# Fourier branch on sums and differences of mirror tokens, folded by VectorE as it empties the transposes' bank

## Chip, cores and metric

The kernel runs on all 8 cores of one Trainium2 chip. Each core computes one half (2048 tokens) of one of four sequences. The metric is device time in microseconds of the slowest core.

## What is computed

One encoder block. `h` is the modulated RMSNorm of `x`. Branch A is neighbourhood attention on a 64 x 64 grid. Branch B takes the real part of a 2-D DFT over all 4096 positions and the 128 channels of each of 4 groups, so every core needs all 4096 tokens of its sequence for it. Then come gates, an output projection and an MLP.

```python
h = _rmsnorm(x, norm1_w[l]) * (1.0 + scale1) + shift1
z = h @ w_in[l] + b_in[l]
q, k, v, u, g_a, g_b = jnp.split(z, split_pts, axis=-1)
y_na = _neighbourhood_attention(q, k, v, rpb[l]) @ w_na_out[l]
y_fn = _fourier_mix(u) @ w_fn_out[l] + b_fn_out[l]
merged = jax.nn.sigmoid(g_a) * y_na + jax.nn.sigmoid(g_b) * y_fn
x = x + gate1 * (merged @ w_o[l])
h2 = _rmsnorm(x, norm2_w[l]) * (1.0 + scale2) + shift2
x = x + gate2 * (jnp.square(jax.nn.relu(h2 @ w_mlp_in[l])) @ w_mlp_out[l])
```

## The kernel before

Every engine runs a program written out by hand; semaphores alone tie the engines together, and each engine works strictly in its written order.

**Opening (0 to about 74 us).** SyncE loads the first x tiles (`x_in`, L1158), GpSimd's queue loads the first four column blocks of `w_ada` (L1053) and then the q, k, v weights (L1055, L1060), each cast from f32 to bf16 on the way. The shift and scale of the first norm come from M = 1 matmuls (L399).

**Phase A (to about 183 us).** The list `phase_a_steps` orders projections `P`, x tiles (`S` square, `L` rsqrt, `D` scaling in `scale_x`, L823) and transposes `B`. Eight `w` steps make the Fourier weight `Wup` (w_in's u columns times the channel DFT), one `b` step its bias row; VectorE copies each out of PSUM (L876, L878).

**Attention (about 183 to 382 us).** There are 128 items (16 row pairs `lp` x 8 heads). Items go in pairs: at the even item TensorE writes the next pair's scores (L470), ScalarE takes the exponential of all of them at once (L735), VectorE multiplies by the bias table (`probs`, L906 and L912), and TensorE multiplies by V (L571) in each item. Only one score buffer exists, so the next scores wait for the exponential. The Fourier branch is spread over the items as "fillers" by the table `filler()`:

- In each of 8 cycles `M` of 11 items, two tiles of 128 own tokens and two tiles of the core's other half are handled. `T` transposes the other half's scaled tiles (L497), in two halves of 4 channel blocks, and VectorE applies scale and shift per channel while it empties the bank (L947, four instructions of 128x256 for each half). `V` multiplies by `Wup` (L509, 8 matmuls of 512 columns) for each of `h` = 0 (own tokens, taken from `hT_own` with a stride of 16 tokens) and `h` = 1 (the other half). ScalarE empties it to `Vb` (L747).
- `X` is the first DFT step over rows, two matmuls of 512 columns (L516, L517), emptied by VectorE (x = 0, L957) or ScalarE (x = 1, L752). SyncE writes the result to a scratch in HBM (`rows_out`, L1173).
- `S`, `L`, `D` prepare the coming other-half tiles in cycles 0 to 5 (L678, L682, L823). `m` computes further modulation blocks. `F` folds the rows of `w_fn_out` by VectorE (L968), from item 73 on, each third item; its two DMAs (L1181, L1182) are issued behind `rows_out` on SyncE.
- From item 102 on, `Z` is the second DFT step, 4 matmuls of 128 columns (L534); ScalarE empties partitions 64 to 127 (L760), then VectorE partitions 0 to 64 (L965), one behind the other.

All of these (but S, L, D, F) share three PSUM banks, given out in rotation: `spare_free` makes TensorE wait until the bank's content of three fillers ago has been emptied.

**The rest (382 us on)** is merging with gates, output projection and MLP; TensorE does not wait there.

## Time and profile before

| | |
|---|---|
| median of 3 runs | 1055.92 us (1055.33 to 1057.68) |
| profiled execution, its time | 1056.18 us |
| profiled execution, span of the slowest core (core 5) | 1054.6 us |
| spans of the 8 cores | 1043.5 to 1054.6 us |
| granted clock of core 5, mean | 0.977 |
| PE, DVE, ACT, POOL busy | 92%, 45%, 38%, 20% |

Times are counted from the first instruction of core 5. "Busy" of TensorE counts the pipelined tail of matmuls too, so 92% is not the peak rate. The averages hide the stages: after 382 us TensorE is always busy, and it is in the attention stage that four units share the work.

### The profile page before, as it was taken

To read this page: it belongs to the slowest core of one execution; us is meant where nothing else is said; L and a number is where in the kernel's file an instruction comes from. 1 tells how busy PE (TensorE), PEld (TensorE's weight loads), DVE (VectorE), ACT (ScalarE), POOL (GpSimd) and SP (SyncE) were. 2 spreads that over 40 slices of the span, in tenths; PEclk is the share of its full clock that TensorE was granted. 3 is DMA by queue.
4 is the path that set the end of the run, shared out by engine and by line. 5 is a ranking of instruction groups with operands and counts; after the bars stand their busy time and mean duration, and the time that the engine had idled before them with its cause. 6 is when DMAs were issued, how large, how long until landed. Compare 5 with 4: busy or idle time off the path is not lost.

```text
span 1054.6 us, 16388 instructions; the slowest of 8 cores (1043.5 to 1054.6 us)
## 1 busy us (share of the span) xinstructions
PE 966.9 (92%) x6032; PEld 483.1 (46%) x6032; DVE 473.8 (45%) x854; ACT 398.7 (38%) x648; POOL 212.8 (20%) x166
## 2 busy tenths in 40 slices
PE   1359998998888889999999999999999999999998
PEld 1124444565555644444444544444444444444443
DVE  1117756666666832222224753344334344334333
ACT  3147887766656822222226741111111111111110
POOL 3004234000100024434324461011501070000000
PEclk9969999999998889999999999999999999999999
DMA  9985926676585691010119771040404040000113
GB/s 177 169 160 109 198 70 163 136 138 164 89 168 156 172 140 40 21 40 21 41 64 228 267 180 61 1 80 16 145 1 80 1 120 1 1 1 21 79 62 160
DMA packets 61341, 103.85 MB, mean 98 GB/s; under 512 B 4304, under 2 KB 40272, under 8 KB 61264
## 3 DMA queue, kind: packets, MB, share of 16 engines
q0 software_dynamic: 31856, 32.25, 21.5%
q1 hardware_dynamic: 29408, 70.56, 20.9%
q8 instruction: 51, 0.84, 0.3%
q14 instruction: 26, 0.21, 0.1%
HBM read 122.45 MB, written 12.58 MB: 128 GB/s over the span
## 4 chain that ended last, share of the span: by engine, by line
PE 80%; DMA 8%; ACT 4%; DVE 3%; issue 3%; POOL 1%; another core or an unknown queue 1%; SPq 0%; DVEq 0%; ACTq 0%; POOLq 0%
PE ps_all L661 21%; PE ps_all L645 21%; PE ps_all L550 11%; PE ps_all L509 4%; PE ps_all L429 4%; DMA arena<-x 4%; DMA arena<-w_ada 3%; PE ps_all L595 3%; PE ps_all L623 3%; PE ps_all L592 3%; PE ps_all L433 3%; PE ps_all L470 2%; ACT arena L735 2%; PE ps_all L571 1%; DMA arena<-wfn_b 1%
## 5 line engine op out<-in xcount | busy, mean ns | idle before, releaser
L645 PE MATMUL ps_all<-arena 128*128 128x512 bf16 x1024 | 223.6, 379 | 0.0
L661 PE MATMUL ps_all<-arena 128*128 128x512 bf16 x1024 | 223.5, 379 | 0.0
L799 ACT ACTIVATE arena<-ps_all 128x512 f32<-128x512 f32 x128 | 76.3, 597 | 336.4 <-PE ps_all L645 334.6
L661 PEld LDWEIGHTS ps_all<-arena 128*128 128x128 bf16 x1024 | 100.0, 98 | 121.0
L645 PEld LDWEIGHTS ps_all<-arena 128*128 128x128 bf16 x1024 | 100.3, 98 | 120.2
L1033 DVE SCALAR_TENSOR_TENSOR arena<-ps_all,arena 128x512 bf16<-128x512 f32 x128 | 88.5, 692 | 138.9 <-ACT arena L799 138.9
L1049 DVE TENSOR_TENSOR arena<-ps_all,arena 128x512 f32<-128x512 f32 x128 | 88.5, 692 | 122.4 <-PE ps_all L661 122.4
L550 PE MATMUL ps_all<-arena 128*128 128x512 bf16 x512 | 118.1, 385 | 0.0
L1133 POOL TENSOR_TENSOR arena<-arena 128x1024 bf16<-128x1024 f32 x32 | 75.3, 2363 | 113.6 <-PE ps_all L661 73.4
L735 ACT ACTIVATE arena<-ps_all 128x1280 bf16<-128x1280 f32 (+1 forms) x64 | 77.5, 1210 | 44.9 <-PE ps_all L470 43.3
L429 PE MATMUL ps_all<-arena 128*128 128x512 bf16 (+1 forms) x288 | 71.4, 396 | 16.7 <-DMA arena<-w_in 14.9
L550 PEld LDWEIGHTS ps_all<-arena 128*128 128x128 bf16 x512 | 50.8, 99 | 62.3 <-issue 3.8
L1001 DVE TENSOR_TENSOR arena<-ps_all,arena 128x512 f32<-128x512 f32 x32 | 22.1, 692 | 123.1 <-ACT arena L776 123.1
L509 PE MATMUL ps_all<-arena 128*128 128x512 bf16 x256 | 68.1, 390 | 5.4 <-DVE arena L957 2.8
L776 ACT ACTIVATE arena<-ps_all,arena 128x512 f32<-128x512 f32 x32 | 22.0, 687 | 126.2 <-PE ps_all L595 126.2
L906 DVE TENSOR_TENSOR arena<-arena 128x1280 bf16<-128x1280 bf16 x56 | 46.1, 823 | 44.8 <-ACT arena L735 44.5
L1117 POOL TENSOR_TENSOR arena<-arena 128x512 bf16<-128x512 f32 x32 | 40.4, 1264 | 116.2 <-DVE arena L1002 116.2
L623 PE MATMUL ps_all<-arena 128*128 128x512 bf16 x256 | 56.5, 379 | 0.1
L429 PEld LDWEIGHTS ps_all<-arena 128*128 128x128 bf16 x288 | 28.8, 103 | 51.1 <-issue 27.8
L893 DVE SCALAR_TENSOR_TENSOR arena<-ps_all,arena 128x512 bf16<-128x512 f32 (+2 forms) x36 | 25.9, 720 | 42.6 <-ACT arena L725 41.4
L1089 POOL TENSOR_SCALAR arena<-arena 128x512 bf16<-128x512 f32 (+1 forms) x20 | 31.2, 1562 | 66.9 <-DVE arena L893 66.8
L571 PEld LDWEIGHTS ps_all<-arena 128*128 128x128 bf16 x624 | 34.4, 101 | 21.4 <-issue 5.6
(110 smaller groups left out, 998.6 us busy)
## 6 DMA issues: line engine op xcount, KB each, us to landing
arena<-x SPq DMA_DIRECT2D x50, 512.0 KB, 7.8
arena<-w SPq DMA_DIRECT2D x32, 512.0 KB, 3.6
arena<-w_ada POOLq DMA_DIRECT2D x12, 1024.0 KB, 12.9
arena<-w POOLq DMA_DIRECT2D x32, 256.0 KB, 8.4
out<-arena SPq DMA_DIRECT2D x16, 512.0 KB, 2.7
arena<-w_in POOLq DMA_DIRECT2D x14, 512.0 KB, 23.4
scr_rows<-arena SPq DMA_DIRECT2D x32, 128.0 KB, 2.8
arena<-scr_rows SPq DMA_DIRECT2D x16, 256.0 KB, 3.0
```

Source lines behind the costliest of these rows:

```text
L429: ins = e.matmul(out[:, 0:n], lhsT=Wqkv["qk".index(kind)][:, kc, idx * 128:(idx + 1) * 128], rhs=hts[:, kc, 0:n], start=(kc == 0), stop=(k ...
L509: ins = e.matmul(spare(key), lhsT=lhsT, rhs=Wup[:, kc, :], start=(kc == 0), stop=(kc == 7))
L550: e.matmul(bank(kb + g), lhsT=Wg[oc // 2][:, kc, oG], rhs=hT_own[:, kc, cols], start=(kc == 0), stop=(kc == 7))
L623: ins = e.matmul(pair(g % 2)[:, hc], lhsT=mT[:, oc, g * 128:(g + 1) * 128], rhs=Wo[:, oc, hc], start=(oc == 0), stop=(oc == 7))
L645: ins = e.matmul(bank(n % 4), lhsT=W1q[qt % 2][:, kc, fc * 128:(fc + 1) * 128], rhs=h2T[:, kc, tb * 512:(tb + 1) * 512], start=(kc == 0), ...
L661: ins = e.matmul(bank(4 + n % 4), lhsT=aTq[i % 2][:, fc, tl * 128:(tl + 1) * 128], rhs=W2q[qt % 2][:, fc, hc], start=(fc == 0), stop=(fc = ...
L735: e.activation(out=tmpS[i % 2][:, 0:nk], in_=PS_all[:, 0:nk], func=AF.Exp)._wait_ge(s_S, i + 1).then_inc(s_ex)
L799: e.activation(out=sqf[n % 2], in_=bank(n % 4), func=AF.Square).then_inc(s_sqf)
L906: ins = e.tensor_tensor(out=P, in0=S, in1=tab[:, 0:1280], op=ALU.mult)._wait_ge(s_ex, i + 1)
L1033: e.scalar_tensor_tensor(out=aTq[i % 2][:, fc, :], in0=bank(n % 4), scalar=0.0, in1=sqf[n % 2], op0=ALU.is_gt, op1=ALU.mult)._wait_ge(s_sq ...
L1049: e.tensor_tensor(out=acc[g][:, hc], in0=bank(4 + n % 4), in1=acc[g][:, hc], op=ALU.add).then_inc(s_ac2)
L1133: e.tensor_tensor(out=W2q[qt % 2][:, fc, :], in0=stg2[i % 2], in1=gate2_bc, op=ALU.mult).then_inc(s_w2)
```

## The change

Each tile of own tokens is paired with a tile of their mirror tokens (position 4096 - n). For the even channels of the channel DFT only the sum of a token and its mirror matters, for the odd ones only the difference. So `T` now transposes one whole mirror tile (8 transposes into one bank), and VectorE adds and subtracts it and the own tile, straight out of that bank and out of `hT_own` (stride 16 tokens), into `hsum` and `hdif`: two tensor_tensor of 128x1024. Columns of `Wup` are reordered (260 even, then 252 odd), and `V` is 8 matmuls of 260 columns from `hsum` and 8 of 252 from `hdif`, each group closed by a one-row product that adds the shift term `c_row`. The per-channel scale is now folded into the scaling of the x tiles: `scale_x` from tile 18 on is a scalar_tensor_tensor with a row `g_bc`. That row needs two broadcast loads and 16 matmuls of 512 columns in the opening. `X` is one matmul, emptied by ScalarE both times. `Z` is 5 matmuls of 64 columns, emptied by ScalarE and VectorE in turn, all 128 partitions at once. `C` and `A` are two small products made once. Cycles start two items later and `F` one item earlier. The pieces below stand in this order: the table of fillers, TensorE's `V` and `X`, VectorE's `T` and `scale_x`, SyncE's queue.

```diff
 def filler():
+        b = 4 + 11 * M
+        for t in range(2):
+            fill[b + 5 * t - 3].append(("T", M, t))
+            fill[b + 5 * t].append(("V", M, t, 0))
+            fill[b + 5 * t + 1].append(("V", M, t, 1))
+            for e in range(2):
+                fill[b + 5 * t + 4 + e].insert(0, ("X", M, t, e))
+    fill[2].append(("C",))
+    fill[5].append(("A",))
...
-        fill[73 + 3 * r].append(("F", r))
+        fill[72 + 3 * r].append(("F", r))
...
-                        lhsT = hTs[M % 2][:, kc, t * 128:(t + 1) * 128] if h == 1 else hT_own[:, kc, 2 * M + t::16]
-                        ins = e.matmul(spare(key), lhsT=lhsT, rhs=Wup[:, kc, :], start=(kc == 0), stop=(kc == 7))
+                    for kc in range(8):
+                        ins = e.matmul(spare(key)[:, cols], lhsT=(hdif if part else hsum)[t][:, kc, :],
+                                       rhs=Wup[:, kc, cols], start=(kc == 0), stop=False)
+                        if kc == 0:
+                            ins._wait_ge(s_g, 2 * (2 * M + t) + part + 1)
+                    ins = e.matmul(spare(key)[:, cols], lhsT=ones2[0:1, :], rhs=c_row[:, cols], start=False, stop=True)
...
-                    e.matmul(spare(f), lhsT=frow[0][x], rhs=Vb[2 * t], start=True, stop=False)
-                    e.matmul(spare(f), lhsT=frow[1][x], rhs=Vb[2 * t + 1], start=False, stop=True).then_inc(s_mu)
+                    ins = e.matmul(spare(f), lhsT=frow[x], rhs=Vb[t], start=True, stop=not own)
...
-                        ins = e.tensor_scalar(out=hTs[M % 2][:, kc, :], in0=tp[:, k * 256:(k + 1) * 256],
-                                              scalar1=gs1[:, kc:kc + 1], scalar2=sh1[:, kc:kc + 1], op0=ALU.mult,
-                                              op1=ALU.add)
+                    tp = spare(f).bitcast(BF16).rearrange("p (k i) -> p k i", k=8)
+                    own = hT_own[:, :, 2 * M + t::16]
+                    e.tensor_tensor(out=hsum[t], in0=tp, in1=own, op=ALU.add)._wait_ge(s_mu, END[f]).then_inc(s_g)
+                    e.tensor_tensor(out=hdif[t], in0=own, in1=tp, op=ALU.subtract).then_inc(s_g)
...
+                        e.scalar_tensor_tensor(out=xs[n % 4], in0=xin[n % 4], scalar=stat[:, n:n + 1], in1=g_bc, op0=ALU.mult,
+                                               op1=ALU.mult).then_inc(s_xs)
...
+                    e.dma_start(out=g_bc, in_=bada_d[:, 1024:2048].partition_broadcast(128)).then_inc(s_gin, 16)
+                    e.dma_start(out=n1w_bc, in_=n1row_d.partition_broadcast(128)).then_inc(s_gin, 16)
+                    e.wait_ge(s_wa[1], 16)
```

How the order of instructions moves is seen at three places. The first is VectorE in the middle of the cycles (cycle 3). Before, L906 is `probs`, L920 and L926 and L931 are attention's own, L947 and L957 empty `T` and `X`, L823 scales x:

```order
L947 TENSOR_SCALAR arena<-ps_all,arena 128x256 x4
L931 TENSOR_TENSOR arena<-ps_all,arena 128x4x128
L957 CAST arena<-ps_all 128x512
L920 RECIPROCAL arena<-ps_all 128x4
L906 TENSOR_TENSOR arena<-arena 128x1280
L926 TENSOR_TENSOR arena<-ps_all,arena 128x256
L823 TENSOR_SCALAR arena<-arena 128x1024 x2
L906 TENSOR_TENSOR arena<-arena 128x1280
L947 TENSOR_SCALAR arena<-ps_all,arena 128x256 x4
L920 RECIPROCAL arena<-ps_all 128x4
L906 TENSOR_TENSOR arena<-arena 128x1280
L926 TENSOR_TENSOR arena<-ps_all,arena 128x256
```

After the change, same place (L982 is `probs`, L996, L1002 and L1007 attention's own, L1023 and L1024 the sum and the difference, L876 scales x):

```order
L1023 TENSOR_TENSOR arena<-ps_all,arena 128x1024
L1024 TENSOR_TENSOR arena<-arena,ps_all 128x1024
L996 RECIPROCAL arena<-ps_all 128x4
L982 TENSOR_TENSOR arena<-arena 128x1280
L1002 TENSOR_TENSOR arena<-ps_all,arena 128x256
L876 SCALAR_TENSOR_TENSOR arena<-arena 128x1024 x2
L982 TENSOR_TENSOR arena<-arena 128x1280
L1007 TENSOR_TENSOR arena<-ps_all,arena 128x4x128
L996 RECIPROCAL arena<-ps_all 128x4
L982 TENSOR_TENSOR arena<-arena 128x1280
L1002 TENSOR_TENSOR arena<-ps_all,arena 128x256
L1023 TENSOR_TENSOR arena<-ps_all,arena 128x1024
```

The four short instructions for each half of `T` became two long ones for each tile, and the copy for `X` is gone.

The second is TensorE in the same cycles. Before, L470 is scores, L571 the product with V, L484 attention's transposes, L509 `V`, L516 and L517 `X`:

```order
L470 MATMUL ps_all<-arena 128x128 x10
L516 MATMUL ps_all<-arena 128x512
L517 MATMUL ps_all<-arena 128x512
L509 MATMUL ps_all<-arena 128x512 x4
L571 MATMUL ps_all<-arena 128x65 x5
L509 MATMUL ps_all<-arena 128x512 x4
L571 MATMUL ps_all<-arena 128x65 x5
L470 MATMUL ps_all<-arena 128x128 x10
L509 MATMUL ps_all<-arena 128x512 x4
L571 MATMUL ps_all<-arena 128x65 x5
L484 MATMUL ps_all<-arena 128x128 x4
L509 MATMUL ps_all<-arena 128x512 x4
```

After it, L492 is scores, L616 the product with V, L506 attention's transposes, L516 here `T`, L387 the modulation `m`, L556 `X`, L535 and L539 `V`:

```order
L492 MATMUL ps_all<-arena 128x128 x10
L516 MATMUL ps_all<-arena 128x128 x8
L387 MATMUL ps_all<-arena 128x1 x32
L616 MATMUL ps_all<-arena 128x65 x10
L492 MATMUL ps_all<-arena 128x128 x10
L556 MATMUL ps_all<-arena 128x512
L616 MATMUL ps_all<-arena 128x65 x5
L506 MATMUL ps_all<-arena 128x128 x4
L556 MATMUL ps_all<-arena 128x512
L535 MATMUL ps_all<-arena 128x260 x8
L539 MATMUL ps_all<-arena 128x260
L616 MATMUL ps_all<-arena 128x65 x5
```

`V` stands in 4 of 11 items now instead of 8, and some items have no filler of the Fourier branch.

The third is SyncE's queue at the start. Before, all x tiles follow each other (the fifth waits for `w_ada`), and the broadcast rows of the gates come behind them:

```order
L1151 DMA arena<-smalls 128x115
L1152 DMA arena<-cst 128x896
L1158 DMA arena<-x 128x1024 x18
L1164 DMA arena<-b_ada 128x1024
L1165 DMA arena<-b_ada 128x1024
```

After it, two broadcast loads stand behind the fourth x tile:

```order
L1228 DMA arena<-smalls 128x118
L1229 DMA arena<-cst 128x768
L1234 DMA arena<-x 128x1024 x4
L1238 DMA arena<-b_ada 128x1024
L1239 DMA arena<-n1row 128x1024
L1234 DMA arena<-x 128x1024 x14
L1242 DMA arena<-b_ada 128x1024
```

They are issued before the wait for `w_ada`, so they run beside its loads.

## Rows read from the trace of the kernel before

**Rows 1.** Stretches: PE, PEld, DVE, ACT, POOL busy; PEclk; DMA share; GB/s.
```profile
0.00:74.00 74.00, 22.86 (x203) 12.67 (x204) 10.59 (x30) 20.40 (x39) 8.83 (x14) 0.87 1.00 174
74.00:182.60 108.60, 103.83 (x599) 51.64 (x596) 70.56 (x132) 86.08 (x155) 40.46 (x34) 0.99 0.58 132
182.60:295.10 112.50, 100.65 (x1182) 64.29 (x1182) 73.52 (x165) 74.84 (x106) 7.80 (x9) 0.98 0.69 134
295.10:330.20 35.10, 31.70 (x328) 19.60 (x328) 22.56 (x47) 20.15 (x24) 0.00 (x0) 0.95 0.75 171
330.20:342.80 12.60, 8.73 (x129) 6.38 (x129) 8.74 (x17) 8.04 (x8) 0.00 (x0) 0.69 0.53 141
342.80:370.00 27.20, 22.54 (x352) 17.87 (x352) 21.93 (x52) 22.79 (x40) 0.00 (x0) 0.89 0.59 166
```

**Rows 2.** The chain that ended last, opening: start, length, what.
```profile
4.60 35.95 DMA arena<-w_ada
...
70.03 3.57 PE ps_all L429 x8
```

**Rows 3.** DMA of the first 80 us by queue: packets, MB, share of 16 engines.
```profile
q1 hardware_dynamic: 1728, 5.53, 23.4%
```

**Rows 4.** ScalarE's exponentials (L735): first of item 0, of item 68, and two later.
```profile
184.24 1.02 ACT L735 ACTIVATE arena<-ps_all 128x1024 bf16<-128x1024 f32 x1 [0.58 <-PE ps_all L470]
...
295.11 1.24 ACT L735 ACTIVATE arena<-ps_all 128x1280 bf16<-128x1280 f32 x1 [0.52 <-PE ps_all L470]
...
336.38 1.24 ACT L735 ACTIVATE arena<-ps_all 128x1280 bf16<-128x1280 f32 x1 [0.90 <-PE ps_all L470]
...
338.51 1.24 ACT L735 ACTIVATE arena<-ps_all 128x1280 bf16<-128x1280 f32 x1 [0.90 <-PE ps_all L470]
```

**Rows 5.** Groups by line, whole span: count, busy us, mean ns, idle before.
```profile
L509 PE MATMUL ps_all<-arena 128*128 128x512 bf16 x256 | 68.1, 390 | 5.4 <-DVE arena L957 2.8 <-DVE arena L947 1.6 <-DVE arena L845 0.7
...
L509 PEld LDWEIGHTS ps_all<-arena 128*128 128x128 bf16 x256 | 26.8, 123 | 25.4 <-issue 10.9
...
L645 PEld LDWEIGHTS ps_all<-arena 128*128 128x128 bf16 x1024 | 100.3, 98 | 120.2
...
L645 PE MATMUL ps_all<-arena 128*128 128x512 bf16 x1024 | 223.6, 379 | 0.0
...
L947 DVE TENSOR_SCALAR arena<-ps_all,arena 128x256 bf16<-128x256 bf16 x64 | 21.7, 404 | 1.3 <-PE ps_all L497 1.3
...
L957 DVE CAST arena<-ps_all 128x512 bf16<-128x512 f32 x16 | 10.9, 684 | 0.0
...
L823 DVE TENSOR_SCALAR arena<-arena 128x1024 bf16<-128x1024 f32 x34 | 25.0, 778 | 29.3 <-ACT arena L683 29.3
...
L968 DVE SCALAR_TENSOR_TENSOR arena<-arena 128x512 bf16<-128x512 f32 x8 | 6.0, 746 | 3.4 <-DMA arena<-wfn_b 3.4
...
L1023 DVE TENSOR_TENSOR arena<-ps_all,arena 128x1024 f32<-128x1024 f32 x16 | 19.6, 1225 | 25.3 <-PE ps_all L623 19.4 <-DMA arena<-x 5.9
...
L1002 DVE SCALAR_TENSOR_TENSOR arena<-ps_all,arena 128x512 f32<-128x512 f32 x32 | 23.8, 742 | 0.0
...
L760 ACT ACTIVATE arena<-ps_all 64x256 bf16<-64x256 f32 (+1 forms) x33 | 10.8, 368 | 8.9 <-PE ps_all L534 8.0 <-PE ps_all L537 0.7
...
L965 DVE CAST arena<-ps_all 65x256 bf16<-65x256 f32 (+1 forms) x33 | 12.2, 404 | 1.1 <-ACT arena L760 1.0
```

**Rows 6.** Order of time around 250 us, TensorE and VectorE.
```profile
250.19 1.06 PE L509 MATMUL ps_all<-arena 128*128 128x512 bf16 x4 [1.19 <-DVE arena L947]
...
248.68 1.36 DVE L947 TENSOR_SCALAR arena<-ps_all,arena 128x256 bf16<-128x256 bf16 x4
```

**Rows 7.** Three stretches: busy time, then the granted TensorE clock.
```profile
308.00:312.00 4.00, 2.41 (x26) 1.43 (x27) 3.55 (x7) 0.43 (x2) 0.00 (x0) 0.89 0.25 64
...
312.00:316.00 4.00, 3.97 (x38) 2.64 (x36) 2.40 (x6) 1.51 (x2) 0.00 (x0) 0.68 0.84 147
...
352.00:370.00 18.00, 13.99 (x250) 11.17 (x248) 15.76 (x39) 16.33 (x29) 0.00 (x0) 1.00 0.59 166
```

303 lines of the change are left out of this document (185 added, 118 removed).

## Prediction, made before the changed kernel was run

> **What bounds the kernel now.** I read the busy time by stretch first [rows 1]. After 382 us TensorE never waits, and the change touches nothing there, so all of it must come out of the first 382 us. There, four stretches differ. In the first 74 us the 16 DMA engines are full (share 1.00) while TensorE is busy 22.9 us; the chain says the same: 36 us of `w_ada`, and TensorE's first steady matmul is at 70.03 us, when the k weights have landed [rows 2]. In phase A (74 to 183 us) TensorE is busy 103.8 of 108.6 us. In the attention stage with its 8 cycles (183 to 330 us) TensorE is busy 132 of 148 us, VectorE 96, ScalarE 95. In the last part (330 to 370 us) the pace is set elsewhere: with no filler at all, exponentials follow each other every 2.13 us [rows 4], since scores and exponential share one buffer. No pair of items can go faster than about this floor.
>
> The period of a cycle matters most. The exponential of item 0 starts at 184.24 us, that of item 68 at 295.11 us [rows 4]: 110.9 us for 68 items, 1.63 us each, **17.9 us for a cycle of 11 items**, 6.2 cycles. The floor would be 5.5 x 2.13 = 11.7 us. The busy times of 182.6 to 295.1 us, divided by these 6.2 cycles, give for each TensorE 16.3 us, VectorE 11.9, ScalarE 12.1 [rows 1]. So TensorE is the bound, with 1.6 us of waits in each cycle. Where it waits, VectorE is late with a bank: at 250.19 us `V` waits 1.19 us until VectorE has emptied `T` [rows 6].
>
> **The change, part by part.**
>
> *TensorE's cycle.* A matmul of 512 columns takes 223.6 us / 1024 = 0.218 us in a steady row [rows 5]. A cycle has 32 of `V` and 8 of `X`: 7.0 + 1.7 us. Afterwards `V` is 2 x (9 x 260 + 9 x 252) columns; by columns, 4608 x 0.218 / 512 = 3.9 us (one-row products counted in full), and `X` is 4 matmuls, 0.9 us. Transposes, scores and V products stay. TensorE: 16.3 - 8.7 + 4.8 = 12.4 us for a cycle. Weight loads were not the limit and are not now: 98 ns or so lie beside a matmul.
>
> *VectorE's cycle.* Removed: `T`, 8 x (21.7 / 64 = 0.34) = 2.7 us; two `X` copies, 2 x 0.684 = 1.4; scaling of two x tiles, 2 x (25.0 / 34 = 0.735) = 1.5 [rows 5]. Added: four tensor_tensor of 128x1024 with one operand in PSUM. No row has it in bf16. L1023 has 1024 elements out of PSUM in f32, 1.225 us; from L957 (512 elements, 0.684) to it, 512 elements cost 0.54 us, 1.06 ns each. If bf16 halved this, it would be 0.7 us, the bound below; but L947 reads bf16 out of PSUM, 256 elements in 0.404 us, and 256 fewer than L957's 512 should be 0.413 at f32's rate. So bf16 gains nothing there, and I take 1.2 us, 4.8 for a cycle. The two scalings become scalar_tensor_tensor of 1024 f32 elements; L968 is this form at 512 elements, 0.746 us, and 512 more at the 0.54 us that separate L1023 from L957 make 1.25, so 2.5 us. VectorE: 11.9 - 5.6 + 7.3 = 13.6 us. **VectorE becomes the busiest engine of the cycle.**
>
> *ScalarE's cycle.* It loses two `Vb` copies and gains two for `X`: 12.1 as before.
>
> *What the cycle will take.* It can't be under 13.6 us, and it can't reach it either: VectorE works in order and gets its work in lumps. `T` is now one lump of 2.4 us, scaling one of 2.5, where a pair of items besides needs `probs` and attention's share, some 1.3 us. I followed 22 items with the durations above, two pairs of which are heavy on VectorE for each pair that is heavy on TensorE. A pair with a lump takes 3.7 to 3.8 us on VectorE (1.3 + 2.4), against 1.8 to 2.7 on TensorE, and there are three in each 5.5 pairs; in the pair with `V`, TensorE takes 3 us and VectorE waits for the next exponential. `probs` of the next pair can be made at most one pair ahead, so only one pair's difference is evened out. This left VectorE idle for about 2.4 us in each cycle and gave 16.0 us. I take **16.2 us, a gain of 1.7**, with 15.0 to 17.9 as bounds (13.6 plus half of the idle time; the lumps not evened out at all, 3 x 3.8 + 2.5 x 2.6 = 17.9).
>
> Now the sum, against the profiled execution's 1056.2 us:
>
> - **Opening: +3.5 us.** Two broadcast loads of 0.52 MB each, written to 128 partitions, 256 packets of 4 KB in all, run beside `w_ada` in a stretch where DMA is full. The queue of the x tiles took 23.4% of 80 us for 5.53 MB [rows 3], 18.7 us of all engines, so 1.05 MB costs 3.5 us by bytes and 2.8 by packets; everything behind, TensorE's start at 70.03 us included, moves by it. Bounds: 1.5, if part of it fits in the last microseconds before 74 us; 6.0, if the two loads move only at the stretch's mean rate of 174 GB/s [rows 1]. The 16 matmuls for the row lie in TensorE's waits for `w_ada` and cost nothing; without that cover 3.5 us (16 x 0.218) and twice that at half clock.
> - **Phase A: +0.5.** Nine copies of `Wup` and its bias are cut into three each (about +0.3 us each on VectorE), the row costs 2.6 us and four scalings 0.5 us more each: +7.3 us on VectorE, busy 70.6 of 108.6 us. TensorE hides them unless a bank comes late, hence 0.5 (0 to 3).
> - **First cycle: +1.0.** `C` (8 matmuls of 512 columns, 1.7 us) and `A` (0.9) are extra, in items with little else (0 to 2.6).
> - **Items 0 to 68: 6.2 x 1.7 = -10.5.**
> - **Items 68 to 90: -1.6.** Here there is no scaling but `F`. VectorE's 22.6 us for 22 items [rows 1] become 22.6 + 2 x (4.8 - 2.7 - 1.4) = 24.0, with 2.4 us of idle time for each cycle 28.8; but `F` waits for its DMA (3.4 us before [rows 5]) and comes one item nearer to it, so 4.7 us: 33.5 against 35.1.
> - **Items 91 to 102: 0.** There the pace is the floor of 2.13 us.
> - **`Z`: -2.2.** Before, each is emptied by ScalarE (0.368 us) and then by VectorE (0.404) [rows 5]: 2.5 in a pair put 0.9 us on ScalarE beside an exponential of 1.24, so 12.3 pairs took 27.2 us [rows 1], 2.2 each. In turn, this is half on each; down to the floor saves 0.08 to 0.2 for each pair, 1.7 with the shorter first one, and 0.5 at the end, where the last copy no longer waits for ScalarE. TensorE's extra 33 matmuls stay under the floor.
> - **Clock: +1.5.** When TensorE idles more, its clock falls: in 308 to 312 us it was busy 2.4 of 4 us and then ran at half of 2.4 GHz (mean 0.68 in the next 4 us), while at 14.0 of 18 us it kept full clock [rows 7]. With 12.4 of 16.2 us it stands between, and I allow for three such spells of 3 to 4 us, each costing 0.5.
>
> Sum: 1056.2 + 3.5 + 0.5 + 1.0 - 10.5 - 1.6 - 2.2 + 1.5 = 1048.4. The profiled execution is 0.3 above the median, so **1048**.
>
> **A read with a long stride.** VectorE reads `hT_own` with a step of 16 bf16 elements. No row shows VectorE doing so in SBUF. Nearest are TensorE's weight loads with the same step: L509's mean is 123 ns with half of them strided, against 98 for L645, so 148 for a strided one, 1.5 times as much; and VectorE's read of PSUM with a step of 8 f32 in L1002, which at 742 ns for 512 elements is no slower than L968 without steps, 746 [rows 5]. The second is the same engine and carries more weight with me. The Trainium skill's page "SBUF — State Buffer" (section "Door 1: The DMA port swizzle (why `[64,N]` ≈ `[32,N]`)") says that SBUF has lines of 16 bytes and that each access which goes to a new line pays, so that steps are free up to 8 bf16 elements. By that rule each of the four tensor_tensor would be slower here, and the kernel too; what it would make of the time is worked out as the first rival, from rows. For PSUM the same paragraph of the Trainium skill names lines of 8 bytes; for VectorE's reads, L1002's row does not bear out a price.
>
> **Rivals.**
>
> 1. *The stride costs.* At the weight load's ratio, 1.5 x 1.08 us of streaming, each tensor_tensor takes 1.75 instead of 1.2, +2.2 us on VectorE for each of the 8.2 cycles in items 0 to 90, which is nearly the whole gain: 1048 + 8.2 x 2.2 = 1066. At twice the time, +4.3: 1083. It decides from about 0.9 us more in a cycle on. For it: the weight loads. Against it: L1002. Chance 0.14.
> 2. *The lumps are not evened out*, the cycle stays near 17.5 us, and what is left is the opening against `Z`: 1048.4 + 6.2 x 1.3 + 1 = 1057. For it: at 250.19 us [rows 6] TensorE waits right behind 1.36 us of `T` already. Against: the pair ahead evens out some. Chance 0.15.
> 3. *The clock halves for long parts of the stage.* At half clock TensorE's cycle grows by 4.8 us for `V` and `X`, 0.4 us for each pair and 0.4 for `T`, to 19.8 us; for half of the time, mean 16.1 of TensorE plus VectorE's waits, about 17.8: 1060. For it: 0.69 in 330 to 343 us, where TensorE is busy 8.7 of 12.6 us [rows 1]. Against it: a slower TensorE is busier and comes back. Chance 0.08.
> 4. *Nearly all of the saved work shows*: cycles of 14.5 us, 1048.4 - 8.2 x 1.7 = 1034. It needs VectorE to idle less than 1 us in each, or the tensor_tensor at 0.7 us. Chance 0.08.
>
> My forecast, 1040 to 1054, has 0.55. **Range:** 1036 to 1067 leaves out most of case 4 and the worse half of case 1. A measurement of this kernel tells about 0.2% (2 us) from no change. Faster by more: 0.55 x 0.95 + case 4, 0.61. Within 0.2%: half of case 2 and a bit of the forecast, 0.13. Slower: 0.26.
>
> **What would show it.** Steady period of 15 to 17 us for 11 items; `hsum` and `hdif` at 1.1 to 1.3 us each (1.7 or more is rival 1); the scaling at 1.2 to 1.3; VectorE busy near 84% in items 0 to 68, with TensorE waiting for it; TensorE's first matmul with k weights at 73 to 74 us (70.0 if the broadcasts were free); `F`'s first wait of 4 us or more; `Z` pairs at 2.0 to 2.15 us; clock over 0.95 in the cycles. Wrong if a period over 17.5 or under 14.8 us shows, or if TensorE waits for scores and exponentials, not for VectorE.

## The result and the profile after

The changed kernel takes 1114.15 us (median of 4 runs, 1112.64 to 1115.31), the kernel before 1055.62 beside it: ratio 1.0556, 95% interval 1.0537 to 1.0575. It is slower by 59 us; 1048 was forecast, and 1067 was the upper end of the range. The profiled span is 1113.1 us (core 5). Where some executions of a kernel fell in the chip's slower state, its median and ratio below are of the fast ones alone.

The same stretches as in [rows 1], cut at the same events (first k weights, item 0, item 68, item 90, item 102, end of the exponentials); columns: PE, PEld, DVE, ACT, POOL busy; PEclk; DMA share; GB/s.

```profile
0.00:78.00 78.00, 29.21 (x219) 15.01 (x220) 13.73 (x36) 20.48 (x39) 8.78 (x14) 0.92 1.01 178
78.00:188.00 110.00, 103.69 (x598) 51.46 (x596) 73.24 (x150) 86.36 (x156) 40.65 (x34) 0.99 0.66 133
188.00:338.00 150.00, 113.27 (x1192) 72.73 (x1192) 101.23 (x128) 73.78 (x107) 7.81 (x9) 0.73 0.62 105
338.00:383.00 45.00, 31.46 (x337) 20.74 (x336) 31.76 (x39) 19.85 (x23) 0.00 (x0) 0.80 0.51 105
383.00:397.00 14.00, 9.01 (x128) 6.82 (x128) 8.37 (x17) 8.47 (x9) 0.00 (x0) 0.62 0.74 195
397.00:434.00 37.00, 35.67 (x414) 25.32 (x414) 19.65 (x44) 21.22 (x29) 4.38 (x5) 0.50 0.64 121
```

The third row holds most of it: the same 68 items take 148 us instead of 111. TensorE is busy for 113 of 150 us, at 0.73 of its clock, where it was busy for 101 of 112 at 0.98. The last row has the whole Z stretch at half clock (0.50, that is 1.2 GHz). The two exponentials that answer to items 0 and 68 in [rows 4]:

```profile
189.52 1.02 ACT L781 ACTIVATE arena<-ps_all 128x1024 bf16<-128x1024 f32 x1 [0.79 <-PE ps_all L492]
337.92 1.24 ACT L781 ACTIVATE arena<-ps_all 128x1280 bf16<-128x1280 f32 x1 [0.93 <-PE ps_all L492]
```

148.4 us for 68 items, 24.0 us for a cycle of 11, against 17.9. The groups that answer to [rows 5], whole span (count, busy us, mean ns, idle before):

```profile
L535 PE MATMUL ps_all<-arena 128*128 128x260 bf16 (+1 forms) x256 | 51.7, 371 | 19.2 <-DVE arena L1024 16.8
L1023 DVE TENSOR_TENSOR arena<-ps_all,arena 128x1024 bf16<-128x1024 bf16 x16 | 31.9, 1991 | 1.4 <-PE ps_all L516 1.4
L1024 DVE TENSOR_TENSOR arena<-arena,ps_all 128x1024 bf16<-128x1024 bf16 x16 | 31.7, 1982 | 0.0
L876 DVE SCALAR_TENSOR_TENSOR arena<-arena 128x1024 bf16<-128x1024 f32 x16 | 20.0, 1291 | 0.0
L1043 DVE SCALAR_TENSOR_TENSOR arena<-arena 128x512 bf16<-128x512 f32 x8 | 6.0, 744 | 1.8 <-DMA arena<-wfn_b 1.8
```

The sum (L1023) and the difference (L1024) take 1.99 and 1.98 us each, not 1.2; the scaling 1.29, as forecast. `V` (L535) waits 16.8 us for VectorE's difference. It is not alone in that. TensorE's longest waits from item 0 to item 90 (189.5 to 383 us; columns: us in total, times, longest us):

```profile
PE ps_all L535 <- DVE arena L1024: 16.8, 7, 3.5
PE ps_all L556 <- DVE arena L1024: 13.5, 5, 4.1
PE ps_all L492 <- ACT arena L781: 5.8, 12, 0.8
PE ps_all L506 <- DVE arena L1024: 5.7, 2, 3.3
PE ps_all L383 <- DVE arena L1024: 4.0, 1, 4.0
```

`X` (L556), attention's transposes (L506) and a modulation block (L383) read nothing that the difference writes. What they share with it is a PSUM bank; section 3 takes this up. The chain of waits shows one hand-over in cycle 3: start, length, what.

```profile
261.47 2.00 DVE arena L1023
263.47 1.91 DVE arena L1024
265.38 0.14 issue
265.51 1.89 PE ps_all L535 x8
267.40 0.33 PE ps_all L539
267.73 0.39 PE ps_all L616 x5
```

VectorE's 3.9 us stand whole on the chain and `V` stands behind them. Eight matmuls of 260 columns take 1.89 us there, where they take 0.86 at full clock (section 3): the granted clock from 264 to 270 us is 0.50.

**How stages are compared.** In each profiled run the starts of the 64 large exponentials of each core cut its span. The table has the median over the eight cores, in us (so rows do not add up exactly): start of item 0's exponential, then the stages up to item 68, item 90, item 102, the 62nd exponential (`Z`), and the end. The forecast's +1.5 for the clock belongs to no column. The kernels below the line are experiments that follow.

| | item 0 | 0-68 | 68-90 | 90-102 | Z | rest | span |
|---|---|---|---|---|---|---|---|
| before | 181.7 | 110.7 | 33.9 | 12.5 | 25.1 | 683.2 | 1047.7 |
| forecast change | +4.0 | -9.5 | -1.6 | 0 | -1.7 | -0.5 | |
| after | 187.2 | 148.1 | 45.1 | 12.8 | 28.1 | 686.1 | 1107.5 |
| --- | | | | | | | |
| e3 no scale row | 182.1 | 148.0 | 45.0 | 12.8 | 28.2 | 686.4 | 1103.8 |
| e4 Z columns | 185.9 | 147.9 | 45.1 | 12.8 | 26.7 | 686.7 | 1105.5 |
| e5 step 4 | 188.4 | 118.8 | 37.0 | 12.9 | 28.1 | 685.9 | 1072.6 |
| e11 step 4, T earlier | 187.6 | 111.4 | 35.4 | 12.8 | 28.1 | 685.8 | 1061.5 |
| e15 step 4, no shift row | 185.8 | 111.3 | 34.8 | 13.3 | 28.1 | 685.8 | 1058.4 |
| e16 step 4, added matmuls | 184.3 | 128.0 | 37.5 | 12.6 | 28.1 | 686.0 | 1077.3 |
| e1 unit step | 188.8 | 104.5 | 33.2 | 12.9 | 28.1 | 685.7 | 1054.2 |
| e6 runs of four | 187.0 | 103.5 | 33.3 | 12.8 | 28.1 | 685.6 | 1049.7 |
| e8 runs, added matmuls | 185.4 | 111.8 | 35.5 | 12.7 | 26.9 | 685.1 | 1056.2 |
| e7 runs, Z columns | 184.6 | 103.5 | 33.4 | 12.8 | 26.7 | 684.9 | 1045.4 |
| e9 late row loads | 184.7 | 102.2 | 32.0 | 12.8 | 26.5 | 684.1 | 1045.3 |
| e10 T earlier | 183.7 | 104.0 | 33.4 | 12.8 | 26.6 | 684.8 | 1045.6 |
| e12 e9 and e10 | 185.0 | 101.6 | 33.3 | 12.8 | 27.2 | 685.8 | 1045.3 |
| e13 rows in gate buffers | 182.4 | 102.1 | 33.2 | 12.8 | 26.3 | 685.8 | 1042.8 |
| e14 and T earlier from 2 | 184.2 | 100.6 | 34.3 | 12.9 | 26.4 | 684.1 | 1044.0 |

Each ratio is to the kernel before, run beside it: 1055.6 us beside the changed kernel, 1055.4 beside e1 to e4, 1053.6 beside e5 to e8, 1052.8 beside e9 to e12, 1052.6 beside e13 to e16. Between these groups compare ratios, not medians.

### The profile page after: what moved, and what is told of

It reads as the page before. It is cut to its first block, busy times and chain, and to the rows that moved or that the text cites. A ratio compares the mean times of both kernels' runs of the same rounds, so it can differ in the third digit from the quotient of the medians.

```text
span 1113.1 us, 16388 instructions; the slowest of 8 cores (1104.0 to 1113.1 us)
## 1 busy us (share of the span) xinstructions
PE 992.7 (89%) x6097; PEld 500.0 (45%) x6097; DVE 510.5 (46%) x817; ACT 392.3 (35%) x632; POOL 213.1 (19%) x166
## 4 chain that ended last, share of the span: by engine, by line
PE 77%; DMA 7%; DVE 7%; issue 3%; ACT 3%; POOL 1%; another core or an unknown queue 1%; SPq 0%; DVEq 0%; POOLq 0%; ACTq 0%
PE ps_all L706 20%; PE ps_all L690 20%; PE ps_all L595 10%; PE ps_all L451 5%; DMA arena<-w_in 4%; PE ps_all L535 4%; DMA arena<-x 3%; PE ps_all L637 2%; PE ps_all L640 2%; DVE arena L1024 2%; PE ps_all L455 2%; PE ps_all L492 2%; PE ps_all L616 2%; PE ps_all L668 2%; DVE arena L1023 2%
## 5 line engine op out<-in xcount | busy, mean ns | idle before, releaser
L690 PE MATMUL ps_all<-arena 128*128 128x512 bf16 x1024 | 223.6, 379 | 0.0
L706 PE MATMUL ps_all<-arena 128*128 128x512 bf16 x1024 | 223.5, 379 | 0.0
L706 PEld LDWEIGHTS ps_all<-arena 128*128 128x128 bf16 x1024 | 100.3, 98 | 120.7
L690 PEld LDWEIGHTS ps_all<-arena 128*128 128x128 bf16 x1024 | 100.1, 98 | 120.4
L595 PE MATMUL ps_all<-arena 128*128 128x512 bf16 x512 | 117.5, 383 | 0.0
L595 PEld LDWEIGHTS ps_all<-arena 128*128 128x128 bf16 x512 | 50.5, 99 | 61.6 <-issue 2.4
L982 DVE TENSOR_TENSOR arena<-arena 128x1280 bf16<-128x1280 bf16 x56 | 45.8, 818 | 50.7 <-ACT arena L781 50.7
L535 PE MATMUL ps_all<-arena 128*128 128x260 bf16 (+1 forms) x256 | 51.7, 371 | 19.2 <-DVE arena L1024 16.8
L823 ACT ACTIVATE arena<-ps_all,arena 128x512 f32<-128x512 f32 x32 | 22.0, 688 | 130.3 <-PE ps_all L640 130.3
L668 PE MATMUL ps_all<-arena 128*128 128x512 bf16 x256 | 56.4, 379 | 2.7 <-DVE arena L1098 2.7
L451 PEld LDWEIGHTS ps_all<-arena 128*128 128x128 bf16 x288 | 28.5, 103 | 51.6 <-issue 27.9
L492 PE MATMUL ps_all<-arena 64*128 64x128 bf16 x624 | 40.1, 258 | 12.3 <-ACT arena L781 9.7
L616 PE MATMUL ps_all<-arena 128*128 128x65 bf16 x624 | 46.4, 218 | 2.7 <-DVE arena L982 2.1
L535 PEld LDWEIGHTS ps_all<-arena 128*128 128x128 bf16 x256 | 30.6, 128 | 32.4 <-DVE arena L1024 18.3
## 6 DMA issues: line engine op xcount, KB each, us to landing
arena<-w_ada POOLq DMA_DIRECT2D x12, 1024.0 KB, 12.8
scr_rows<-arena SPq DMA_DIRECT2D x32, 128.0 KB, 3.4
```

The costliest lines, as they stand in the source:

```text
L451: ins = e.matmul(out[:, 0:n], lhsT=Wqkv["qk".index(kind)][:, kc, idx * 128:(idx + 1) * 128], rhs=hts[:, kc, 0:n], start=(kc == 0), stop=(k ...
L535: ins = e.matmul(spare(key)[:, cols], lhsT=(hdif if part else hsum)[t][:, kc, :], rhs=Wup[:, kc, cols], start=(kc == 0), stop=False)
L595: e.matmul(bank(kb + g), lhsT=Wg[oc // 2][:, kc, oG], rhs=hT_own[:, kc, cols], start=(kc == 0), stop=(kc == 7))
L616: ins = e.matmul(Ops[h // 4][:, h % 4, :], lhsT=Pb[it // 2 % 3][:, pos(it % 2, jj):pos(it % 2, jj) + 128], rhs=Vaug[:, c1 - jj, h, :], sta ...
L668: ins = e.matmul(pair(g % 2)[:, hc], lhsT=mT[:, oc, g * 128:(g + 1) * 128], rhs=Wo[:, oc, hc], start=(oc == 0), stop=(oc == 7))
L690: ins = e.matmul(bank(n % 4), lhsT=W1q[qt % 2][:, kc, fc * 128:(fc + 1) * 128], rhs=h2T[:, kc, tb * 512:(tb + 1) * 512], start=(kc == 0), ...
```

## The experiments

**1. The stride of the own operand.** Three kernels change only which columns of `hT_own` the sum and the difference read; the values of the Fourier branch are then not the reference's.

```diff
-                    own = hT_own[:, :, 2 * M + t::16]
+                    own = hT_own[:, :, (2 * M + t) * 128:(2 * M + t + 1) * 128]                    # e1
+                    step = (1, 2, 4, 8, 12, 14, 16, 16)[M]; own = hT_own[:, :, t:t + 127 * step + 1:step]   # e2
+                    own = hT_own[:, :, t:t + 509:4]                                                # e5
```

> The sum and the difference read 128 neighbouring own tokens (step 1) instead of every 16th, everything else as in the change; the Fourier branch then pairs other tokens than the reference. Theory A, the step alone took the gain: the two tensor_tensor fall from 1.99 to about 1.2 us, the cycle of 11 items from 24.0 us (148.4 us for 68 items) to 16 to 17, and the time from 1114 to 1050 to 1062. Theory B, the step is only part and the rest is the halved clock and banks held too long: the tensor_tensor fall to 1.2 us too, but the cycle stays above 19 us and the time at 1080 or more. Theory C, it is not the step but the bf16 operand in PSUM: the tensor_tensor stay near 2.0 us and the time at 1114.

Measured: 1060.43 us, ratio 1.0040 (1.0016 to 1.0063), 54 us less than after, and 104.5 us for 68 items. The sum:

```profile
L1023 DVE TENSOR_TENSOR arena<-ps_all,arena 128x1024 bf16<-128x1024 bf16 x16 | 10.9, 683 | 0.4 <-PE ps_all L516 0.4
```

The time fits theory A, the price does not: it is 0.68 us, where all theories had 1.2 or more.

> As the change, but the own operand's step is 1, 2, 4, 8, 12, 14, 16, 16 elements in cycles 0 to 7 (other tokens than the reference's are paired). Theory A with a line of 16 bytes: steps 1, 2 and 4 cost 1.2 us, 8 and more 2.0. Theory A with another mechanism: any step over 1 costs 2.0, or the cost grows with the step (1.2, 1.3, 1.4, 1.6 and so on). Theory C: 2.0 us in all cycles.

Measured: 1094.19 us, a single execution. Four of its sums in order of time, with steps of 1, 2, 4 and 8:

```profile
191.16 0.68 DVE L1024 TENSOR_TENSOR arena<-ps_all,arena 128x1024 bf16<-128x1024 bf16 x1
...
209.41 1.21 DVE L1024 TENSOR_TENSOR arena<-ps_all,arena 128x1024 bf16<-128x1024 bf16 x1
...
226.87 1.21 DVE L1024 TENSOR_TENSOR arena<-ps_all,arena 128x1024 bf16<-128x1024 bf16 x1
...
247.11 1.97 DVE L1024 TENSOR_TENSOR arena<-ps_all,arena 128x1024 bf16<-128x1024 bf16 x1
```

There are three prices, not two: 0.68 us at unit step, 1.21 at steps 2 and 4, 1.97 at step 8; steps 12 to 16 stay at 1.93 to 2.00. Steps 5 to 7 were not run. The price of the forecast, 1.2 us, was seen at steps 2 and 4 only. This made a direct test of the rest of the forecast possible:

> The own operand of the sum and the difference has a step of 4 in all eight cycles (four tokens' worth of other columns are used, so the Fourier branch's values are not the reference's), and a row of the earlier run had 1.21 us at this step: exactly the price that the prediction took. It asks whether the price was the prediction's only fault. Theory A, the stride was all: with the tensor_tensor at 1.21 us the cycle arithmetic holds, 68 items take 101 to 104 us, the kernel 1048 to 1056 us. Theory B, the arithmetic of the cycle was wrong as well, since VectorE's time stands in the chain and is not hidden: from 1.98 to 0.68 us (32 us of VectorE in 6.2 cycles) the 68 items went from 148.4 to 107.2 us, 1.28 us for each; 0.53 us more in each of 25 operations gives 107.2 + 17 = 124 us for 68 items, or 120 if it is one for one, and with the two cycles behind 1074 to 1081 us.

Measured: 1077.86 us (1073.59 to 1079.98), ratio 1.0225 (1.0204 to 1.0246); 118.8 us for 68 items. Theory B. Two groups of it, in the attention stage:

```profile
L1023 DVE TENSOR_TENSOR arena<-ps_all,arena 128x1024 bf16<-128x1024 bf16 x16 | 19.4, 1215 | 0.1
L876 DVE SCALAR_TENSOR_TENSOR arena<-arena 128x1024 bf16<-128x1024 f32 x13 | 16.1, 1275 | 0.0
```

Every VectorE price of the forecast is met here (1.21 and 1.28 us), and the kernel is still 30 us over 1048. By ratios, the price above 1.2 us explains 35 us of the miss of 66 (1.0556 - 1.0225), and 31 us lie in the other terms of the sum: by the table, most of it in the cycles (118.8 us against 101.2 forecast for items 0 to 68, 37.0 against 32.3 behind them), then `Z` and what follows it.

**2. The same work without the stride.** A tile now holds four neighbouring columns of the grid in each of 32 rows, and the partners' table and the rows' way to the scratch follow. The whole computation is kept.

```diff
-                    own = hT_own[:, :, 2 * M + t::16]
+                    own = hT_own.rearrange("p k (r c) -> p k r c", c=64)[:, :, :, 4 * j:4 * j + 4]
-                    e.dma_start(out=S_d[:, 2 * M + t + 16 * c::32, :],
+                    e.dma_start(out=S_d[:, 4 * (2 * M + t) + c:4 * (2 * M + t) + 4:2, :],
```

> All of the computation is kept, but a tile of 128 tokens now holds four neighbouring columns of each of the 32 rows of tokens (4j to 4j+3), not every sixteenth token: the table of partners and the rows' way to DRAM follow. VectorE's own operand comes as 32 runs of four tokens, 8 bytes each, 128 bytes apart. If each 16-byte line that is touched has its price and the runs do not hinder the double rate, a tensor_tensor takes 0.7 to 0.8 us and the kernel 1058 to 1064 us. If the double rate needs one unbroken run, 1.2 us and 1074 to 1081 us, like the run with step 4. If a break of the run costs as much as the step of 16 did, 2 us and 1110 to 1114 us.

Measured: 1056.55 us (1054.15 to 1058.50), ratio 1.0027 (1.0015 to 1.0038).

```profile
L1024 DVE TENSOR_TENSOR arena<-ps_all,arena 128x1024 bf16<-128x1024 bf16 x16 | 10.9, 683 | 0.4 <-PE ps_all L516 0.4
L1025 DVE TENSOR_TENSOR arena<-arena,ps_all 128x1024 bf16<-128x1024 bf16 x16 | 10.9, 678 | 0.0
```

Runs of 8 bytes, 128 bytes apart, cost nothing at all against one unbroken run. By ratios, 56 us came back by another order of the tokens (1.0556 - 1.0027).

**3. What the cycle hangs on.** Four kernels. In e8 (on e6) and e16 (on e5) TensorE makes four matmuls ahead of each `V` whose result is overwritten; they write `V`'s own bank and so stand behind its `spare_free`; e15 (on e5) leaves out `V`'s one-row product, so the shift is missing from the mirror tokens; e11 (on e5) and e10 (on e7, below) put `T` one item earlier. On e5 the Fourier values are not the reference's.

```diff
+                        for _ in range(4):                                                          # e8, e16
+                            e.matmul(spare(key), lhsT=ident, rhs=Wup[:, 0, :], start=True, stop=True)
-                    ins = e.matmul(spare(key)[:, cols], lhsT=ones2[0:1, :], rhs=c_row[:, cols], start=False, stop=True)   # e15
-            fill[b + 5 * t - 3].append(("T", M, t))
+            fill[b + 5 * t - (4 if M + t else 3)].append(("T", M, t))                               # e10, e11
```

> The run with runs of four, and ahead of each V, where TensorE waits for VectorE's sum, four matmuls of 512 columns whose result is thrown away: 0.86 us of TensorE each time at full clock, twice in a cycle. Theory clock (the half clock in the first cycles, 0.85 to 0.90 on average from 206 to 240 us in the run with unit steps, is what keeps them at 18.4 us while later ones take 16.6): the granted clock goes to 0.95 or more in the cycles and items 0 to 68 take 2 to 4 us less than with the runs of four alone. Theory chain (scores, exponential, sum and V in a row set the period, the clock is a by-effect): the thrown-away matmuls hide in the wait where there is one and cost where there is none, 0 to 1.7 us for each of the 8 cycles, so 2 to 10 us more.

> The run with step 4 and, ahead of each V, four matmuls of 512 columns whose result is thrown away (0.86 us each time at full clock). In the run with step 4 the sixteen V matmuls take 5.4 us of a cycle at granted clocks of 0.85 to 0.92, against 3.7 to 4.0 us at full clock, and TensorE stands idle for 3.9 us. Theory clock: the filled wait keeps the clock above 0.95, V falls to 4.0 us, the filling hides in the idle time, and the 68 items take 3 to 8 us less than 118.8. Theory chain: filling is in the way, 68 items take 4 to 9 us more.

> The run with step 4, without the one-row product of the shift in each V: four matmuls of 252 or 260 columns fewer in a cycle (the shift is missing from the mirror tokens, and the other columns are as in the run with step 4). It prices one part of TensorE's cycle that the prediction counted by columns, 0.44 us for four. Theory short matmuls: each stands alone with 0.21 us and makes the five V products behind it 0.26 instead of 0.15 us, 0.32 us in all, so 1.3 us of TensorE in a cycle, and since TensorE's work stands on the chain nearly in full (10.7 us of thrown-away matmuls cost 8.3 us in 68 items), 68 items take 6 to 9 us less than 118.8 us and the kernel 1066 to 1071 us. Theory hidden: TensorE waits 3.9 us in each cycle, so nothing on TensorE counts here: 1076 to 1079.

> The run with step 4 (1.21 us for each tensor_tensor, the price of the prediction; other columns, so the Fourier branch's values are not the reference's), with each T but the first one item earlier. Here the hand-over is longer, 2.4 us for each T. Theory hand-over: 68 items fall from 118.0 us to 108 to 114, total 1066 to 1074 us. Theory rate: 116 to 120 us and 1076 to 1080 us in total.

Measured: e8 1064.28 us (ratio 1.0115, 1.0097 to 1.0134), e16 1082.86 (1.0282, 1.0254 to 1.0309), e15 1064.20 (1.0103, 1.0082 to 1.0124), e11 1066.34 (1.0130, 1.0116 to 1.0145). One row of each kernel's slowest core follows, always from exponential 3 to exponential 25, which is four whole cycles (the columns are those of the stretches above). Before:

```profile
189.00:260.80 71.80, 64.10 (x793) 41.38 (x794) 47.42 (x109) 48.79 (x70) 3.55 (x4) 1.00 0.68 147
```

After:

```profile
195.90:289.50 93.60, 69.06 (x804) 46.80 (x803) 66.24 (x86) 48.66 (x71) 3.55 (x4) 0.75 0.59 111
```

e5, step 4:

```profile
198.50:273.60 75.10, 61.11 (x802) 42.47 (x803) 53.02 (x84) 48.54 (x72) 3.55 (x4) 0.88 0.64 138
```

e16, step 4 with the added matmuls:

```profile
191.80:273.40 81.60, 67.35 (x834) 44.63 (x833) 53.21 (x84) 48.30 (x71) 3.55 (x4) 0.91 0.63 127
```

e15, step 4 without the shift row:

```profile
196.60:266.80 70.20, 55.09 (x786) 42.23 (x787) 53.17 (x84) 47.98 (x71) 3.55 (x4) 0.90 0.67 147
```

e6, runs of four:

```profile
194.70:263.50 68.80, 57.59 (x805) 40.98 (x806) 45.12 (x84) 48.22 (x72) 3.55 (x4) 0.93 0.70 150
```

e8, runs of four with the added matmuls:

```profile
191.40:263.80 72.40, 63.73 (x835) 43.57 (x834) 45.25 (x84) 48.39 (x71) 3.55 (x4) 0.95 0.68 144
```

Divide each by four and subtract. The period is TensorE's busy time plus an idle time: before 16.0 + 1.9 = 17.9 us, e5 15.3 + 3.5 = 18.8, e16 16.8 + 3.6 = 20.4, e15 13.8 + 3.8 = 17.6, e6 14.4 + 2.8 = 17.2, e8 15.9 + 2.2 = 18.1, after 17.3 + 6.1 = 23.4. (The slowest core is not typical for e6: the median of its cores is 14.0 + 2.6 = 16.6.) On e5, work added to TensorE (e16) or taken from it (e15) moves the period by nearly its full size and leaves the idle time where it was. On e6 the added 1.7 us make 0.9. In medians over the cores and over 68 items, 10.7 us of thrown-away matmuls (12.4 times 0.86) cost 8.3 us in e8 and 9.2 in e16.

**The wait was not filled.** The expectations of e8 and e16 set out to fill it, but the kernel puts the four matmuls behind it. `spare_free` lets a filler start when the bank's content of three fillers ago has been emptied, and a bank that held `T` counts as empty only behind the difference. Two of TensorE's waits in e16 (L533 is the added matmuls, L558 is `X`, L1026 the difference):

```profile
PE ps_all L533 <- DVE arena L1026: 7.0, 5, 1.9
...
PE ps_all L558 <- DVE arena L1026: 5.6, 3, 2.5
```

In the traces of both kernels the added matmuls never start before the difference has ended. So these runs show that work behind the wait is paid for; whether work inside it would be hidden, and what a clock kept up in that way is worth, was not tested. The granted clock rose a little in both (0.88 to 0.91, 0.93 to 0.95), by less than the added work cost.

**What TensorE waits for is `T`'s bank.** `V`'s first half reads only the sum. But by the order of the fillers, 7 of the 16 `V` take over the bank of their own `T`, and in after exactly these 7 start 0.15 us behind the difference, on all cores; the other nine start at least 0.36 us behind it, and their wait, if any, ends elsewhere. `X`, attention's transposes and modulation blocks meet the same wait when their turn falls on that bank. Over 68 items TensorE is idle for 37.0 us in after, and 30.3 us of it end with the difference; in e5 14.3 of 21.1 us, in e16 14.4 of 21.4, in e6 5.9 of 14.2 (medians of the cores). So in after, e5 and e16 most of the idle time is VectorE's lump, sum and difference, during which a bank is held, and it stands in series with TensorE's work. That the bank's rotation, and not the data, sets most of it is read from the kernel and these traces; no run changes the banks alone.

e15 saved 7.5 us in 68 items, 1.2 us in a cycle, for four products that I had priced at 0.44 us together. The chain shows why, at full clock; first e1, then before, then e15:

```profile
268.02 0.86 PE ps_all L535 x8
268.88 0.21 PE ps_all L539
269.09 0.26 PE ps_all L616 x5
```

```profile
264.56 0.15 PE ps_all L571 x5
...
269.45 0.86 PE ps_all L509 x4
```

```profile
259.32 0.86 PE ps_all L535 x8
260.18 0.15 PE ps_all L615 x5
```

Eight matmuls of half the columns cost what four whole ones did (0.86 us, as counted). But the one-row product takes 0.21 us, and the five products with V behind it 0.26 instead of 0.15: 0.32 us each time. The chain is cut at the ends of matmuls, which the profile models. By their starts the same 0.1 us lies ahead of the one-row product (0.96 us from the first of the eight to it, against 0.86 to the next work in e15) and hardly any behind it. The sum is the same, and by it four products make 1.3 us.

Putting `T` one item earlier is worth 7.4 us in 68 items in e11, where a lump of VectorE is 2.4 us. TensorE's idle time that ends with the difference falls from 14.3 to 4.1 us there. The edit does two things at once: it gives VectorE more time, and it moves the banks, so that 5 `V` instead of 7 meet their own `T`'s. In e10, where the lump is 1.4 us, it gained nothing: this part fell from 5.9 to 1.5 us, but the waits for ScalarE's results grew from 4.3 to 7.2 us and those for `w_ada` from 0.7 to 4.3.

**4. Opening.** e3 leaves out the two broadcast loads, the 16 matmuls and the row they make, so that the mirror tiles lack the norm's scale.

```diff
-                    e.dma_start(out=g_bc, in_=bada_d[:, 1024:2048].partition_broadcast(128)).then_inc(s_gin, 16)
-                    e.dma_start(out=n1w_bc, in_=n1row_d.partition_broadcast(128)).then_inc(s_gin, 16)
...
-                        ins = e.matmul(bank(nb + 3), lhsT=screp[:, kc, :], rhs=wada_buf[nb][:, kc, :], start=(kc == 0),
```

> As the change, without the two broadcast loads, the 16 matmuls of 512 columns and the arithmetic that make the row of scales; the row is set to 1 instead, so the Fourier branch lacks the scale. It prices the opening. Theory 1, by my sum: the first matmul with k weights comes at about 70.3 us instead of 73.96, and the time falls by 3 to 5 us, to 1109 to 1111. Theory 2, the loads were hidden: no change within 1 us. Theory 3, the matmuls' wait for the scale blocks cost more than the loads: over 6 us.

Measured: 1109.53 us, ratio 1.0509 (1.0478 to 1.0539), 4.6 us less than after; item 0's exponential at 182.1 us, the middle of the cores, instead of 187.2 (in the slowest cores alone 188.1 and 189.5). TensorE's last long wait for the k weights ends at 68.4 us before, 72.2 after and 67.1 in e3, again the middle of the cores. So the row costs about what was forecast, 4 to 5 us. Kernels with after's opening start item 0 between 183.7 and 188.8 us, so the timed 4.6 us carry this better than item 0 does.

**5. The clock in the Z stretch.** e4 (on after) and e7 (on e6) add one matmul of 256 columns to each `Z`, into the unused half of its bank.

```diff
+                    ins = e.matmul(spare(f)[:, 256:512], lhsT=X[:, 0:128], rhs=X[:, 0:256], start=True, stop=True)
```

> As the change, with one more matmul of 256 columns in each Z filler, into columns of its bank that nobody reads (33 of them, 3.5 us of TensorE work at full clock). Theory of the clock: the stretch of Z ran at half of 2.4 GHz because the matmuls have so few columns; with the extra columns the clock comes back, a pair of items takes 2.0 to 2.3 us instead of 2.7, and the time falls by 3 to 6 us in spite of the added work. Rival: the clock is low for another reason, the extra work adds 0.27 us or (at half clock) 0.53 us to each pair, and the time rises by 3 to 6 us.

> The run with runs of four, and the extra matmul of 256 columns into the unused half of each Z bank that made the changed kernel 3.5 us faster. If the clock in the Z stretch does not hang on the cycles ahead of it, 2.5 to 4.5 us less than with the runs of four alone, the Z stretch at 24 to 26.7 us instead of 28.1. If the Z stretch's clock was low only because the cycles had left it low, no gain: within 1 us.

Measured: e4 1110.62 us, ratio 1.0520 (1.0489 to 1.0551); e7 1054.39 us (12 runs), ratio 1.0005 (0.9992 to 1.0018). The Z stretch of after, then of e4:

```profile
396.80:424.90 28.10, 27.62 (x348) 20.72 (x349) 16.74 (x37) 16.61 (x24) 0.00 (x0) 0.50 0.60 138
```

```profile
394.80:421.50 26.70, 25.31 (x375) 19.13 (x375) 16.48 (x37) 16.84 (x24) 0.00 (x0) 0.86 0.49 135
```

33 more matmuls, 1.4 us less: the clock is granted at 0.86 instead of 0.50. Here TensorE at half clock is the bound (busy 27.6 of 28.1 us), so the clock is worth more than the work. It is not all of the loss: at 0.86 the stretch is still 1.6 us longer than the 25.1 before. e7 took 2.2 us less than e6, a little under the 2.5 to 4.5 expected; its Z stretch fell from 28.1 to 26.7 us as well, so the low clock there did not hang on the cycles ahead.

**6. Towards a faster kernel.** On e7, which has the whole computation, the two broadcast loads are moved: in e9 behind x tile 11, in e13 also into the gates' buffers, which are free until 128 us, with VectorE finishing the row at projection 20; e14 is e13 with `T` earlier from the third cycle on; e12 is e9 with e10.

```diff
-                if n == 4:
-                    e.dma_start(out=g_bc, in_=bada_d[:, 1024:2048].partition_broadcast(128)).then_inc(s_gin, 16)
-                    e.dma_start(out=n1w_bc, in_=n1row_d.partition_broadcast(128)).then_inc(s_gin, 16)
+                if n == 12:
+                    e.dma_start(out=gate2_bc, in_=bada_d[:, 1024:2048].partition_broadcast(128)).then_inc(s_gin, 16)
+                    e.dma_start(out=n1w_bc, in_=n1row_d.partition_broadcast(128)).then_inc(s_gin, 16)
...
+            fill[b + 5 * t - (4 if M >= 2 else 3)].append(("T", M, t))                              # e14
```

> The run with runs of four and the extra Z columns, with the two broadcast loads of the scale row issued after x tile 11 instead of after tile 3, into buffers that are free then; VectorE empties the row's two banks where it did and adds the bias in one more operation ahead of the multiplication. It prices the opening against the run with the same cycles. If the loads' bytes were the price of the opening (the run without them started item 0 1.3 to 1.5 us earlier than the changed kernel, not 4.6): item 0's exponential 1 to 5 us earlier than in the run it is built on, total 1050 to 1053.5 us. If what the opening costs is the 16 extra matmuls and the order of w_ada's pieces, nothing: 1054 to 1055.5 us.

> The run with runs of four and the extra Z columns, with each T but the first one item earlier, four items ahead of its V instead of three; VectorE's lumps are then three items apart. Theory hand-over (the T and the V behind it stand in one chain, scores and exponential between them, so that VectorE's and TensorE's times add up): more distance lets them overlap, items 0 to 68 take 2 to 6 us less, total 1047 to 1052 us. Theory rate (TensorE's own work, exponentials and w_ada's transfer set the pace when the sum takes 0.68 us): within 1.5 us of 1054.4.

> The late loads and the earlier T together, on the run with runs of four and the extra Z columns: the sum of the two effects, since they lie in different stretches (opening and cycles). With both theories at their middle, 1047 to 1051 us; if neither holds, 1054.

> The run with late loads, but both rows now go to the two gate buffers, which are free until 128 us, and VectorE finishes the row at projection 20 instead of 15, so that it no longer waits 3.2 us for the loads at 92 us and no other load waits for it. If the broadcast loads are what the opening costs (the k weights landed up to 7 us earlier with them out of the way, and the 3.2 us took the gain back), item 0's exponential starts 2 to 4 us earlier than with the loads at the start (184.6 us, middle of the eight cores) and the kernel takes 1050 to 1053 us. If the opening's price is the 16 matmuls and the order of w_ada's pieces: 1054 to 1055.

> The run with the rows in the gate buffers, with T one item earlier from the third cycle on only. With T earlier everywhere, exponentials 14 to 35 came 2.5 us sooner and the second cycle took 3.7 us longer. If both hold one by one, 2 to 3 us less than the run with the rows in the gate buffers alone; if the second cycle's loss only moves to the third, nothing.

Measured: e9 1054.16 us, ratio 1.0015 (0.9995 to 1.0034); e10 1053.67, 1.0010 (0.9994 to 1.0025); e12 1053.73, 1.0005 (0.9990 to 1.0019): three times no difference from the kernel before. e13 1050.58, ratio 0.9977 (0.9963 to 0.9991). **e14 1049.05 us, ratio 0.9965 (0.9950 to 0.9979): faster than both kernels**, than the one before by 0.35%. Its lead over e13, 1.5 us, is no larger than the noise of the two, so the gain of 2 to 3 us expected from the earlier `T` is not shown. The gains expected of e9, e10 and e12 did not come either. e9 moved the wait: one of TensorE's waits up to 110 us (us in total, times, longest us), of e9,

```profile
PE ps_all L451 <- DVE arena L976: 3.5, 2, 3.2
```

and of e13, where the loads landed before they were needed:

```profile
PE ps_all L451 <- DMA arena<-w_in: 13.9, 3, 4.8
...
PE ps_all L451 <- DVE arena L976: 2.0, 3, 0.9
```

Item 0's start varies by up to 12 us between the cores of one run, so its median alone does not carry a difference of 1 or 2 us; the timed ratios do.

## Why the prediction was wrong, step by step

- **The stride (the step that failed first).** The forecast took 1.2 us for a tensor_tensor, with 0.7 as lower bound, and gave the stride 0.14. It weighed two rows: TensorE's strided weight loads, 1.5 times as long, and L1002's read of PSUM with a step, which cost nothing, and it gave the second more weight since it is the same engine. Measured: 1.98 us, 2.9 times the 0.68 at unit step. The row that was given more weight reads PSUM, f32 and in another form; which of these makes the difference no run shows, only that it did not carry over. The weight loads, in SBUF, did. The Trainium skill's page "SBUF — State Buffer" (section "Door 1: The DMA port swizzle (why `[64,N]` ≈ `[32,N]`)") puts a price on each access to a new line of 16 bytes. The runs agree that the price comes by then: 1.21 us at a step of 4, 1.97 at a step of 8, which is 16 bytes. The page counts steps as free up to 8 bf16 elements; here 8 already pays in full and 2 costs 1.21 instead of 0.68, and the measurement decides. Runs of four, 8 bytes each, have no price (0.68).
- **Rival 1 was the right mechanism, and its effect was too small.** Its two prices, 1.75 us and twice the streaming, enclose the measured 1.98, but it counted VectorE's extra time one for one: at 1.98 us that gives 1048 + 8.2 x 3.1 = 1073. Measured between steps 4 and 16: 3.1 us of VectorE in a cycle (0.77 times 4) made 4.6 us of period (23.4 - 18.8, from the rows of four cycles). With the longer wait the granted clock fell from 0.88 to 0.75, and TensorE's busy time grew by 2.0 us for the same work. The other 31 us of the miss are there at step 4 already.
- **"bf16 gains nothing there" was wrong.** The argument compared two operations of other forms. At unit step 1024 elements take 0.68 us, the lower bound. This error hid part of the first one: with 0.7 us the forecast would have been lower still.
- **TensorE's cycle, 12.4 us.** Two terms were mis-sized. The one-row products and what they do to their neighbours cost 1.3 us, not 0.44; and `V` runs at half clock part of the time. In e5's four cycles TensorE is busy 15.3 us in a cycle, 0.7 less than before, where 3.9 less was forecast. In e14 from exponential 14 to 36, where the clock is nearly full (0.97), TensorE is busy 14.0 us in a cycle against 16.8 before, 2.8 less (medians of the cores). So of the missing 3.2 us, 1.1 is work that was never saved (0.84 of it by the one-row products), and the rest goes with the clock.
- **VectorE's cycle, 13.6 us: right.** 53.02 us in four cycles of e5, 13.3 each.
- **What the cycle will take, 16.2 us: the step that failed next.** The forecast let VectorE set the period: 13.6 us of work and 2.4 of idle time, with TensorE's work beside it. With VectorE's price and load as forecast, e5 has a period of 18.8 us, in which VectorE is idle for 5.5 us. The forecast evened out VectorE's lumps but never asked what TensorE may not do while a lump lasts. A bank that holds `T` is not given out before the difference has ended, and 14.3 us of TensorE's idle time in 68 items of e5 end there. TensorE's idle time of 3.5 us is close to 16.2 - 12.4 = 3.8, but the forecast did not derive it; that it fits is luck.
- **"VectorE becomes the busiest engine" was wrong.** In four cycles of e5 TensorE is busy for 61.1 us and VectorE for 53.0, in after 69.1 and 66.2. VectorE's side of the comparison was right, TensorE's 12.4 was not. It was also the wrong thing to reason from: both engines' time in a hand-over stands in the period.
- **Clock: +1.5.** It was too small: for the same work TensorE is busy 16.9 us in a cycle of after and 14.0 in e6 (medians), which is 18 us in 6.2 cycles, though not all of it need stand in the period. In `Z` alone the change was +3.0 us instead of -1.7, of which 1.4 came back with the clock in e4. The granted clock stayed at 0.50 up to 433 us. The rest of the kernel, in which nothing was changed, took 2.9 us more; with the clock up again in e4's `Z` it took 686.7 us, so the clock of `Z` is not shown to be the cause. Rival 3 had it at a chance of 0.08, with a sum for the attention stage alone. That "a slower TensorE comes back" fails in `Z`, where it is busy 27.6 of 28.1 us at half clock and stays there.
- **Items 68 to 90: -1.6.** Measured +11.2, with the price of the forecast (e5) +3.1. `F` waits 1.8 us for its DMA, not 4.7.
- **Opening: +3.5, phase A +0.5.** Measured +5.5 up to item 0, e3 gives 4.6 in total. TensorE's first steady matmul with k weights came at 73.96 us on the profiled core, as forecast (73 to 74), and 3.8 us later than before in the middle of the cores. Moving the loads alone (e13 against e7) gave back about 3 us. Cause and size stand.
- **What was told right:** the scaling (1.29 us), the opening, VectorE's load, items 90 to 102 (+0.3), and that TensorE would wait for VectorE and not for the exponentials. None of it decided.
- **Slips in the sums, which decide nothing:** `V`'s 3.9 us belong to twice the 4608 columns printed; 13.6 plus half of the idle time is 14.8, not 15.0; the chance of a faster kernel comes to 0.60, not 0.61.

What stays open: how much of the idle time another rotation of the banks, or `V`'s first half started behind the sum, would give back. In 68 items of e6 TensorE is idle for 14.2 us: 5.9 end with the difference, 4.5 with ScalarE's results (the exponential above all) and 2.0 with `w_ada`, whose transfers land 8 to 16 us after their issue in e1 (medians of the cores; on single cores `w_ada`'s part is 0 to 3.4). e10 shows that these parts do not come back one by one. The 1.6 us that `Z` is longer at a clock of 0.86, and the 2.9 us of the rest, have no cause shown.

## What to carry to other kernels

Price an operand by a row of its own memory and form, and by the bytes between its elements, before anything else; here a step of 16 in SBUF was worth 56 us, and another order of the same tokens gave it back. Where engines hand over in written order, busy times on both sides of a hand-over add up: ask what the chain is, not which engine is fullest. Ask also who else needs the buffer that a long operation holds: a wait named after the difference was mostly a wait for its bank. To fill a wait, put the work ahead of it. Count short matmuls one by one from a chain, not by columns. When a change takes work from TensorE in a stage where it waits for others, part of the saving can be paid back as clock (1.00 before, 0.93 in e6's four cycles), and a stage can stay at half clock although TensorE is busy nearly all of the time (27.6 of 28.1 us in `Z`).

## What the runs showed of the hardware

- VectorE's tensor_tensor on 128x1024 bf16 with one operand in PSUM: 0.68 us with unit steps, and the same with the SBUF operand in runs of four elements 128 bytes apart; 1.21 us at steps 2 and 4; 1.93 to 2.00 us at steps 8 to 16. The Trainium skill's page "VectorE: DVE Perf Modes" (section "The perf-mode tier table (the rule you actually need)") has a tensor_tensor with any operand in PSUM at the single rate in its table. Measured, 1024 elements take 0.68 us against 1.21. The 0.53 us between them are half of the 1.08 us of streaming that the forecast took from f32 rows, so it reaches the double rate.
- Adding a matmul of 256 columns to each of 33 groups made a stretch shorter, 26.7 instead of 28.1 us, by the granted clock, 0.86 instead of 0.50.
- A one-row product of 252 or 260 columns at the end of a group of eight costs 0.32 us, three times its columns: 0.21 us for itself and 0.1 more around it.
- TensorE's weight loads for `V` before the change: 144 ns in the middle with a step of 16 bf16 elements, 98 ns without.
